# Chunked attention stage: one piece per step, one ring of three banks, one exponential of 1024 columns for both head parities

## The chip, the cores and the metric

The kernel runs as one program on the eight NeuronCores of one Trainium2 chip. The metric is the time on the device in microseconds (us), of the slowest core. TensorE does the matmuls, ScalarE the activations, VectorE and GpSimd elementwise work, and SyncE issues the DMAs. Every engine works through its own list of instructions in order and waits on semaphores for the others. SBUF is the working memory, and PSUM with eight banks of 512 fp32 columns takes the results of the matmuls.

## The reference, cut to what matters

One layer over x of 2 x 8192 x 1024 in fp32: a joint projection, chunked band attention (8 heads of 64), a gated delta rule (4 heads of 128), an output projection, and a feed-forward block.

```python
u = rms_norm(h, mix_norm_gain)
aq, ak, av, dqkv, dgate, da, db = split(u @ w_in)
# A: each chunk of 64 queries sees its own and the 8 previous chunks
q, k = rms_norm(aq, q_gain), rms_norm(ak, k_gain)          # per head
p = softmax(q @ k.T * Dh ** -0.5 + rel_bias[clipped distance])
o_att = rms_norm(p @ av, att_out_gain)
# B: gated delta rule over dqkv, giving o_dn
h = h + concat([o_att, o_dn]) @ w_out
h = h + square(relu(rms_norm(h) @ w_ff1)) @ w_ff2
```

## The kernel before

**Roles.** The four cores of each half of the chip take one batch row. Core c has role c % 4, given as (npre, nown) in blocks of 256 tokens: (2, 10), (10, 9), (20, 7) and (26, 6). It runs the delta rule over npre + nown blocks and writes the output of its nown blocks alone. So cores 0 and 4, 1 and 5, 2 and 6, 3 and 7 run the same program each, and NT, the number of query tiles of 128 tokens, is 20, 18, 14 and 12. Each role runs three stages with a barrier between them: the delta rule (its lines before 1200), the attention stage, which the change touches, and the feed-forward stage (from line 1640).

**Steps.** In the attention stage each engine has a function (`pe_att`, `act_att`, `dve_att`, `pool_att`, `sp_att`) that loops over the same steps a from A0 to A1. Query tile i has five score blocks r = 0 to 4 of 128 keys, and step a = 5i + r makes the scores of block r. In the order of TensorE's queue a step holds: the scores of step a (8 matmuls of 64 x 128, two banks, ps[0] for the even and ps[1] for the odd heads, with two bias matmuls of 512 columns ahead where r is 2 or more); a projection piece, if one is due (8 matmuls of 512 columns); the head norm of the piece of the step before, if it was k or q (one matmul of 512 columns into bank 7, `b7`); the values of step a-1 (8 matmuls of 65 columns into ps[2], ps[3]); at a % 5 == 3 the eight transposes of the finished tile through bank 7, at a % 5 == 4 and 0 the two halves of the output projection (8 matmuls each, bank ps[6]).

**Pieces.** ITEMS lists the projections by groups j of 512 tokens: 4 of k, 4 of q (not for j = 0) and up to 4 of v, for which the input is `uA[j % 2]`, reloaded from `u_keep` by `load_u` (1 MB, SyncE's queue). STEP places them. Before the change the pieces alternate between ps[4] and ps[5] and lie at base(j) + 3m // 2, two in three steps, with base(j) = 20 (j - 2). So groups 0 and 1 come at steps -36 to -4, ahead of the first scores. For role (26, 6) there are 44 pieces and 60 steps of scores. A k or q piece passes ScalarE's Square (L1418), the norm matmul (L1331), ScalarE's Ln (L1426) and Exp (L1428), and VectorE's product (`finish`, L1485, two steps after the piece), which frees its bank. A v piece is copied by VectorE one step after it (L1474).

**The rest of a step.** ScalarE takes the exponentials of the scores (`exps`, L1437), one activation of 512 columns for each parity into PT, and scores of the next step wait for both. GpSimd zeroes half a block of PT at a % 5 == 0 (L1562), which `values` of r = 0 waits for, and makes the output norm's small operations at a % 5 == 1. VectorE normalizes the heads at a % 5 == 0 (`out_heads`, L1494, L1498), scales them (L1523), copies the transposes (L1529) and adds the residual to both output halves (`residual`, L1506).

**Weights.** 65 to 69 pieces of weights pass through the stage for the attention and the feed-forward stage, each a DMA of 512 KB into one of three buffers stg (issued by SyncE when the third piece before it is converted) and a conversion. Three bias pieces (L1548), eight of Wout (L1551) and 24 of W1 (L1553, W1a) and some of W2 (L1555) are GpSimd's; the last 20 (index NEARLY on) are VectorE's (L1461, L1463). `conv_step` sets the step of each: the first 11 from step -30, the next to NEARLY spread from step -10 to AEND, two steps after the last piece, the last 20 from AEND + 1 to A1 - 4. SyncE's loop issues at each step first the loads of weights, then `load_u`, then the store of an output tile, then the load of a residual tile, each behind its own wait.

## Time and profile before

| | us |
|---|---|
| median of the three runs shown | 1713.82 |
| lowest and highest run | 1707.58, 1766.1 |
| the profiled execution | 1718.1 |
| its span (core 7, the slowest) | 1716.2 |
| spans of cores 0 and 4 | 1576.1, 1578.2 |
| TensorE busy in it | 1419.6 (83%) |
| ScalarE busy | 871.2 (51%) |
| VectorE busy | 820.2 (48%) |
| GpSimd busy | 652.4 (38%) |

The span is the time from the first to the last instruction of the slowest core. The rows further below come from this one execution. In a timeline each row is a run of equal instructions; a matmul's length holds its way through the array, so the distance of two starts, not the length, is what it takes of the engine. The granted clock is the share of TensorE's full speed that it was given in a stretch.

### The profile page before, as it was taken

Reading aid. Unit: us, or ns where it says so; the run is one execution under the profiler, and the core shown is the slowest. Engines: PE = TensorE matmul, PEld = TensorE weight load, DVE = VectorE, ACT = ScalarE, POOL = GpSimd, SP = SyncE. Lnnn points to the kernel's source line nnn. Section 1 sums busy time; section 2 is a strip of 40 time slices with the busy share of each in tenths; the row PEclk is TensorE's granted clock in tenths of the full one; section 3 lists DMA queues with packets and bytes.
Section 4 is the critical chain, followed back from the end, with each engine's and each line's share of the span. In section 5 each row is a group of like instructions: output and inputs, shape, how many; then the busy total and the mean of one; then the engine's idle time right before and its main releaser. Section 6 shows DMA issues by size and latency. Waiting matters only on the chain. (4 is left out here: it accounts for less than half of the span.)

```text
span 1716.2 us, 47586 instructions; the slowest of 8 cores (1576.1 to 1716.2 us)
## 1 busy us (share of the span) xinstructions
PE 1419.6 (83%) x17288; PEld 858.8 (50%) x17288; DVE 820.2 (48%) x1521; ACT 871.2 (51%) x1562; POOL 652.4 (38%) x970
## 2 busy tenths in 40 slices
PE   0678888898888888899999762777787499999998
PEld 0244555555555555555556551233343286776663
DVE  1447676767777676757566984223244200000000
ACT  2455666676676767666566552454444152332220
POOL 2433334443444334443433322977221062442240
PEclk9899999999999999999999875999899699999999
DMA  6634222222222223213010121655457410212001
GB/s 205 220 103 126 70 88 88 75 64 88 88 76 76 64 88 116 85 66 110 27 51 2 51 76 48 202 169 159 171 183 251 167 68 15 73 62 74 32 31 62
DMA packets 56981, 165.94 MB, mean 97 GB/s; under 512 B 6048, under 2 KB 6304, under 8 KB 55712
## 3 DMA queue, kind: packets, MB, share of 16 engines
q1 hardware_dynamic: 56736, 162.70, 29.7%
q8 instruction: 150, 2.46, 0.6%
q14 instruction: 95, 0.78, 0.2%
HBM read 145.90 MB, written 16.78 MB: 95 GB/s over the span
## 5 line engine op out<-in xcount | busy, mean ns | idle before, releaser
L569 PE MATMUL ps<-uT,WW 128*128 128x512 bf16 x1120 | 285.1, 385 | 15.3 <-ACT WW L684 15.3
L1786 POOL TENSOR_TENSOR aT<-rz 128x256 bf16<-128x256 f32 x192 | 117.6, 614 | 201.7 <-ACT rz L1732 201.5
L569 PEld LDWEIGHTS ps<-uT,WW 128*128 128x128 bf16 x1120 | 105.2, 99 | 134.6 <-issue 27.2
L583 PE MATMUL ps<-prw,dgw 128*128 128x512 bf16 x560 | 152.7, 397 | 14.9 <-ACT prw L723 13.5
L732 ACT ACTIVATE thb<-ps 128x512 f32<-128x512 f32 x152 | 90.7, 597 | 137.6 <-PE ps L583 137.1
L623 ACT ACTIVATE ABt<-ps 128x1024 bf16<-128x1024 f32 x128 | 130.8, 1022 | 50.9 <-PE ps L379 33.7
L1732 ACT ACTIVATE rz<-ps 128x256 f32<-128x256 f32 x192 | 73.4, 384 | 118.8 <-PE ps L1673 114.7
L1673 PE MATMUL ps<-nT,W1a 128*128 128x256 bf16 x1152 | 129.7, 276 | 1.3 <-ACT nT L1720 1.3
L1673 PEld LDWEIGHTS ps<-nT,W1a 128*128 128x128 bf16 x1152 | 114.0, 99 | 16.9 <-issue 1.7
L766 DVE TENSOR_TENSOR XY<-ps,XY 128x512 bf16<-128x512 f32 x160 | 109.5, 684 | 18.7 <-PE ps L407 17.8
L1098 POOL COPY prw<-prw 128x3 bf16<-128x3 bf16 x140 | 27.3, 195 | 233.1 <-PE ps L583 232.6
L1074 POOL TENSOR_TENSOR sqk<-ckT 128x512 bf16<-128x512 bf16 x64 | 76.6, 1197 | 99.7 <-DVE ckT L915 99.7
L915 DVE SCALAR_TENSOR_TENSOR cvT<-thb,ps 128x512 bf16<-128x512 f32 x64 | 44.0, 687 | 127.1 <-ACT thb L732 127.1
L992 POOL TENSOR_TENSOR KV<-KV,sc 128x512 bf16<-128x512 bf16 x64 | 66.6, 1041 | 93.7 <-ACT KV L643 93.7
L406 PEld LDWEIGHTS ps<-XY,ABt 64*64 64x64 bf16 x1280 | 53.2, 110 | 97.8 <-issue 97.2
L723 ACT ACTIVATE prw<-ps 128x512 bf16<-128x512 f32 x140 | 83.6, 597 | 35.2 <-PE ps L569 32.9
L406 PE MATMUL ps<-XY,ABt 64*64 64x64 bf16 x1280 | 70.0, 196 | 33.8 <-DVE XY L766 33.8
L1777 DVE TENSOR_TENSOR hr<-ps,hr 128x512 f32<-128x512 f32 x24 | 16.6, 691 | 162.4 <-PE ps L1688 162.4
L855 DVE TENSOR_TENSOR uT<-xTq,rbc 128x1024 bf16<-128x1024 f32 x62 | 92.8, 1498 | 1.0 <-DMA xTq<-xsT 0.6
L1325 PE MATMUL ps<-uA,WW 128*128 128x512 bf16 x224 | 61.8, 429 | 33.6 <-DMA uA<-u_keep 24.5
L643 ACT ACTIVATE KV<-ps 128x1024 bf16<-128x1024 bf16 x64 | 65.6, 1024 | 42.5 <-PE ps L476 42.4
L1437 ACT ACTIVATE PT<-ps 128x512 bf16<-128x512 f32 x100 | 54.2, 594 | 62.3 <-PE ps L1352 60.8
(258 smaller groups left out, 3496.7 us busy)
## 6 DMA issues: line engine op xcount, KB each, us to landing
xTq<-xsT SPq DMA_DIRECT2D x62, 512.0 KB, 4.0
stgA<-w_ff SPq DMA_DIRECT2D x58, 512.0 KB, 4.8
xtok<-xs SPq DMA_DIRECT2D x56, 512.0 KB, 3.7
cqT<-w_in SPq DMA_DIRECT2D x15, 512.0 KB, 6.5
xTq<-w_in SPq DMA_DIRECT2D x12, 512.0 KB, 3.9
xres<-xs SPq DMA_DIRECT2D x12, 512.0 KB, 5.4
out<-xres SPq DMA_DIRECT2D x12, 512.0 KB, 5.0
hn<-out SPq DMA_DIRECT2D x12, 512.0 KB, 4.3
```

What stands on the lines that cost most here:

```text
L406: e.matmul(ps[4][LO, c_:c_ + 64], lhsT=Q[LO, i, 0 if st == 5 else 1, h, :], rhs=X[LO, j, :], start=True, stop=True)
L569: m = e.matmul(bank[:, 0:512], lhsT=Wc(kt, c0, c0 + 128), rhs=U[:, kt, :], start=(kt == 0), stop=(kt == 7))
L583: m = e.matmul(ps[q % 2][:, 0:512], lhsT=dgw[:, p, j, :], rhs=prw[:, p, j:j + 512], start=(j == 0), stop=(j == 3))
L623: e.activation(out=ABt[l % 2][:].rearrange("p i a h c -> p (i a h c)"), in_=ps23[:, 0:1024], func=AF.Copy).then_inc(s_AB, 1)
L723: e.activation(out=prw[:, p, 3:515], in_=ps[q % 2][:, 0:512], func=AF.Copy).then_inc(s_prw, 1)
L732: e.activation(out=thb[NSI[q] % 2][:], in_=ps[q % 2][:, 0:512], func=AF.Tanh, scale=0.5).then_inc(s_th, 1)
L766: e.tensor_tensor(out=flat(X[:]), in0=ps[4][:, 0:512], in1=flat(X[:]), op=ALU.add).then_inc(s_XY, 1)
L855: e.tensor_tensor(out=uT[s % 2][:, 2 * i:2 * i + 2, :], in0=x_, in1=rbc[:].unsqueeze(1).to_broadcast([128, 2, 512]), op=ALU.mult).then_inc ...
L1074: e.tensor_tensor(out=sqk[:, p if p < 4 else p - 4, :], in0=src, in1=src, op=ALU.mult).then_inc(s_sq, 1)
L1673: m = e.matmul(ps[z % 4][:, 0:SBT], lhsT=W1c(kt, ft), rhs=nT[ob % 2][:, kt, :], start=(kt == 0), stop=(kt == 7))
L1732: e.activation(out=rz[z % 2][:], in_=ps[z % 4][:, 0:SBT], func=AF.Relu).then_inc(s_rz, 1)
L1786: e.tensor_tensor(out=aT[ob % 2][:, ft, :], in0=rz[z % 2][:], in1=rz[z % 2][:], op=ALU.mult).then_inc(s_aT, 1)
```

## The change

- **Banks.** ps[0] and ps[1] become the halves of one PSUM tensor ps01 of 1024 columns. `exps` takes both by one activation of 1024 columns into a joint tile PTB with one semaphore in place of two; PT is now a view of it.
- **One ring.** Projection pieces and output halves share three banks ps[4] to ps[6], and the one of step a takes ps[4 + a % 3]. `bank_free` waits for the one that used the bank last: three steps before, where each step has one.
- **Even steps.** The stage begins at step -14. Groups 0 and 1 (20 pieces) go out one per step, all k and q first, then v, so that six v pieces fall in steps 0 to 5. From group 2 on the order is q, k, v, and twelve pieces lie at base(j) + 6 + 5 (m // 3) + m % 3, thus at a % 5 of 1, 2 and 3; the output halves hold 4 and 0. In the role (26, 6) the last piece falls at step 43 where it was at 36.
- **Waits.** The first scores of a group wait for its q pieces, those of r = 4 for its k, and values for their own v piece.
- **Weights and loads.** The first 11 conversions start at step -14, the next spread from -3 to AEND (now 45 for the role (26, 6), 38 before; 83 and 75 for (10, 9); 63 and 55 for (20, 7)), the last 20 from there to A1 - 4. `load_u` of group j is issued at base(j) + 2, four steps ahead of its use as before.

```diff
@@ -71,10 +71,10 @@
...
         s_xfm = sems(root, "xfm0 xfm1")
-        ps01 = [root.enter_context(nc.psum_tensor(f"ps{i}", [128, 512], F32)) for i in range(2)]
+        ps01 = root.enter_context(nc.psum_tensor("ps01", [128, 1024], F32))
         ps23 = root.enter_context(nc.psum_tensor("ps23", [128, 1024], F32))
         ps47 = [root.enter_context(nc.psum_tensor(f"ps{i}", [128, 512], F32)) for i in range(4, 8)]
-        ps = ps01 + [ps23[:, 0:512], ps23[:, 512:1024]] + ps47
+        ps = [ps01[:, 0:512], ps01[:, 512:1024], ps23[:, 0:512], ps23[:, 512:1024]] + ps47
 
...
@@ -1230,7 +1230,8 @@
...
                 vaug = [SB(s1, f"vaug{i}", [128, 4, 8, 65], BF16) for i in range(3)]
-                PT = [[SB(s1, f"PT{p}_{i}", [128, 4, 128], BF16) for i in range(2)] for p in range(2)]
+                PTB = [SB(s1, f"PTB{i}", [128, 8, 128], BF16) for i in range(2)]
+                PT = [[PTB[i][:, 4 * p:4 * p + 4, :] for i in range(2)] for p in range(2)]
                 oatt = SB(s1, "oatt", [128, 512])
...
@@ -1247,27 +1248,36 @@
...
                     s1, "AS Apv Apz Arc Aoa Aon Aom Aor Act Apt Apw Axe")
-                s_xp = pair(s1, "Axp")
+                s_xp = sems(s1, "Axp")[0]
                 s_rl = pair(s1, "Arl")
...
 
-                A0, A1 = -36, 5 * NT + 9
+                A0, A1 = -14, 5 * NT + 9
 
                 def base(j):
-                    return 20 * (j - 2) if j else -36
+                    return 20 * (j - 2)
 
...
                 ITEMS, STEP = [], []
-                for j in range(NA):
-                    it = [("k", j, p) for p in range(4)]
-                    if j:
-                        it += [("q", j, p) for p in range(4)]
+                first = [("k", 0, p) for p in range(4)] + [("k", 1, p) for p in range(4)] + [("q", 1, p) for p in range(4)]
+                first += [("v", 0, p) for p in range(4)] + [("v", 1, p) for p in range(min(4, NT))]
+                for m, x_ in enumerate(first):
+                    ITEMS.append(x_)
+                    STEP.append(A0 + m)
+                for j in range(2, NA):
+                    it = [("q", j, p) for p in range(4)] + [("k", j, p) for p in range(4)]
                     it += [("v", j, p) for p in range(min(4, NT - 4 * (j - 1)))]
...
                         ITEMS.append(x_)
-                        STEP.append(base(j) + 3 * m // 2)
+                        STEP.append(base(j) + 6 + 5 * (m // 3) + m % 3)
+                INDEX = {x_: m for m, x_ in enumerate(ITEMS)}
+                PIECE = {a: m for m, a in enumerate(STEP)}
+                for i in range(NT):
+                    PIECE[5 * i + 9] = ("out", 2 * i)
+                    PIECE[5 * i + 10] = ("out", 2 * i + 1)
                 AT = {a: m for m, a in enumerate(STEP)}
+                ITEMS_AT = range(len(ITEMS))
                 NKQ = [sum(x_[0] != "v" for x_ in ITEMS[:m + 1]) for m in range(len(ITEMS))]
...
@@ -1290,9 +1300,9 @@
...
                     if w < NHEAD:
-                        return -30 + w
+                        return A0 + w
                     if w < NEARLY:
-                        return -10 + (w - NHEAD) * (AEND + 10) // (NEARLY - NHEAD)
+                        return -3 + (w - NHEAD) * (AEND + 3) // (NEARLY - NHEAD)
                     return AEND + 1 + (w - NEARLY) * (A1 - 4 - AEND) // (NW - NEARLY)
...
@@ -1309,14 +1319,22 @@
...
 
+                    def bank_free(a):
+                        last = max([c for c in PIECE if c < a and c % 3 == a % 3], default=None)
+                        if last is None:
+                            return
+                        if PIECE[last] in ITEMS_AT:
+                            e.wait_ge(s_it, PIECE[last] + 1)
+                        else:
+                            e.wait_ge(s_xe, PIECE[last][1] + 1)
+
                     def project(m):
                         kind, j, p = ITEMS[m]
-                        bank = ps[4 + m % 2]
+                        bank = ps[4 + STEP[m] % 3]
                         U = uA[j % 2]
-                        if p == 0 and kind == "k":
+                        if p == 0 and kind == ("k" if j < 2 else "q"):
                             e.wait_ge(s_ul[j % 2], 16 * (j // 2 + 1))
-                        if m >= 2:
-                            e.wait_ge(s_it, m - 1)
+                        bank_free(STEP[m])
                         for kt in range(8):
...
@@ -1337,10 +1355,11 @@
...
                         if r == 0 and i % 4 == 0:
-                            e.wait_ge(s_it, LASTI[j] + 1)
+                            e.wait_ge(s_it, INDEX["q", j, 3] + 1)
+                        if r == 4 and i % 4 == 0:
+                            e.wait_ge(s_it, INDEX["k", j, 3] + 1)
                         if n:
-                            e.wait_ge(s_xp[0], n)
-                            e.wait_ge(s_xp[1], n)
+                            e.wait_ge(s_xp, n)
                         if r >= 2:
...
@@ -1358,8 +1377,9 @@
...
                         V = vaug[(kb // 4) % 3]
-                        e.wait_ge(s_xp[0], n + 1)
-                        e.wait_ge(s_xp[1], n + 1)
+                        if i == 0 or r == 4:
+                            e.wait_ge(s_it, INDEX["v", kb // 4, kb % 4] + 1)
+                        e.wait_ge(s_xp, n + 1)
                         if r == 0:
...
@@ -1384,10 +1404,10 @@
...
                                 converted(e, NHEAD - 1)
-                        if 2 * i + half:
-                            e.wait_ge(s_xe, 2 * i + half)
+                        a_ = 5 * i + 9 + half
+                        bank_free(a_)
                         for kt in range(8):
-                            x_ = e.matmul(ps[6][:, 0:512], lhsT=catT[i % 2][:, kt * 128:(kt + 1) * 128], rhs=Wout[:, kt, half * 512:(half + 1) * 512],
+                            x_ = e.matmul(ps[4 + a_ % 3][:, 0:512], lhsT=catT[i % 2][:, kt * 128:(kt + 1) * 128], rhs=Wout[:, kt, half * 512:(half + 1) * 512],
                                           start=(kt == 0), stop=(kt == 7))
...
@@ -1415,7 +1435,7 @@
...
                             e.wait_ge(s_pn, c - 2)
-                        e.activation(out=sq[c % 2][:], in_=ps[4 + m % 2][:, 0:512], func=AF.Square).then_inc(s_sq, 1)
+                        e.activation(out=sq[c % 2][:], in_=ps[4 + STEP[m] % 3][:, 0:512], func=AF.Square).then_inc(s_sq, 1)
 
...
@@ -1433,8 +1453,7 @@
...
                             e.wait_ge(s_pv, n - 1)
-                        for par in range(2):
-                            e.activation(out=flat(PT[par][n % 2][:]), in_=ps[par][:, 0:512], func=AF.Exp, bias=(hmask if kb < 4 else 0.0)).then_inc(s_xp[par], 1)
+                        e.activation(out=flat(PTB[n % 2][:]), in_=ps01[:, 0:1024], func=AF.Exp, bias=(hmask if kb < 4 else 0.0)).then_inc(s_xp, 1)
 
...
@@ -1465,7 +1484,7 @@
...
                         kind, j, p = ITEMS[m]
-                        bank = ps[4 + m % 2]
+                        bank = ps[4 + STEP[m] % 3]
                         if kind == "v":
...
@@ -1503,7 +1522,7 @@
...
                         x_ = xres[i % 2][:, half * 512:(half + 1) * 512]
-                        e.tensor_tensor(out=x_, in0=ps[6][:, 0:512], in1=x_, op=ALU.add).then_inc(s_xe, 1)
+                        e.tensor_tensor(out=x_, in0=ps[4 + (5 * i + 9 + half) % 3][:, 0:512], in1=x_, op=ALU.add).then_inc(s_xe, 1)
 
...
@@ -1558,7 +1577,7 @@
...
                             for par in range(2):
-                                e.wait_ge(s_xp[par], a + 1)
+                                e.wait_ge(s_xp, a + 1)
                                 e.memset(PT[par][a % 2][0:64, :, 64:128], 0.0).then_inc(s_pz, 1)
...
@@ -1601,7 +1620,7 @@
...
                         for j in range(2, NA):
-                            if a == base(j) - 4:
+                            if a == base(j) + 2:
                                 e.wait_ge(s_pj, LASTI[j - 2] + 1)
...
                         i = (a - 11) // 5
```

## Rows read from the trace of the kernel before

**Rows 1.** Spans and granted clock of three cores
```profile
core 1: 1695.7 us, clock 0.947
...
core 6: 1699.8 us, clock 0.947
core 7: 1716.2 us, clock 0.942
```

**Rows 2.** Core 7 by window: length, busy us of PE, PEld, DVE, ACT, POOL; clock; DMA share; GB/s
```profile
1071.00:1132.00 61.00, 44.48 (x172) 17.03 (x173) 14.37 (x20) 22.50 (x37) 50.76 (x19) 0.92 0.67 220
1132.00:1200.00 68.00, 55.51 (x508) 27.28 (x510) 19.38 (x34) 38.37 (x70) 48.05 (x30) 0.95 0.48 142
1200.00:1281.00 81.00, 63.95 (x544) 30.77 (x540) 25.03 (x45) 37.41 (x72) 21.52 (x31) 0.92 0.53 174
1281.00:1331.00 50.00, 38.53 (x441) 19.87 (x440) 23.42 (x47) 24.14 (x48) 6.00 (x16) 0.97 0.76 248
1331.00:1347.00 16.00, 10.50 (x43) 3.98 (x41) 6.57 (x13) 0.72 (x2) 0.99 (x2) 0.68 0.31 116
```

**Rows 3.** Timeline of core 7, TensorE: start, length, line, [idle before <-releaser]
```profile
1105.46 0.38 PE L1331 MATMUL ps<-sqA,blk_bf 128*128 128x512 bf16 x1
1107.94 0.52 PE L1331 MATMUL ps<-sqA,blk_bf 128*128 128x512 bf16 x1 [2.10 <-ACT sqA L1418]
```

**Rows 4.** Timeline of core 7, GpSimd in the lead
```profile
1075.08 5.60 POOL L1548 TENSOR_TENSOR biasTb<-stgA,smallt 128x1024 bf16<-128x1024 f32 x3 [4.96 <-DMA stgA<-biasT]
...
1085.34 19.76 POOL L1551 TENSOR_SCALAR Wout<-stgA,smallt 128x1024 bf16<-128x1024 f32 x7 [1.09 <-DMA stgA<-w_out]
1105.07 22.57 POOL L1553 TENSOR_SCALAR W1a<-stgA,smallt 128x1024 bf16<-128x1024 f32 x8
```

**Rows 5.** Timeline of core 7, TensorE: a full step and an empty one
```profile
1188.18 1.89 PE L1390 MATMUL ps<-Wout,catT 128*128 128x512 bf16 x8
1190.00 0.40 PE L1352 MATMUL ps<-aqT,akT 64*128 64x128 bf16 x8
1190.33 1.90 PE L1322 MATMUL ps<-WW,uA 128*128 128x512 bf16 x8
1192.07 0.42 PE L1368 MATMUL ps<-vaug,PT 128*128 128x65 bf16 x8
1192.33 0.59 PE L1348 MATMUL ps<-biasTb,ident_bf 128*128 128x512 bf16 x2
1192.85 0.40 PE L1352 MATMUL ps<-aqT,akT 64*128 64x128 bf16 x8
...
1194.63 0.59 PE L1348 MATMUL ps<-biasTb,ident_bf 128*128 128x512 bf16 x2 [1.02 <-ACT PT L1437]
```

**Rows 6.** Timeline of core 7: SyncE's load of group 3 and the matmuls after it
```profile
1196.73 0.36 SPq L1579 DMA_DIRECT2D uA<-u_keep  x1
...
1204.93 3.57 PE L1325 MATMUL ps<-uA,WW 128*128 128x512 bf16 x8 [4.65 <-DMA uA<-u_keep]
```

**Rows 7.** Core 7: two waits of TensorE (timeline), two groups of VectorE
```profile
1161.66 0.38 PE L1377 MATMUL ps<-ident_bf,catA 128*128 128x128 bf16 x4 [0.92 <-ACT nrmA L1426]
...
1282.38 1.89 PE L1390 MATMUL ps<-Wout,catT 128*128 128x512 bf16 x8 [0.32 <-DVE xres L1506]
...
L1485 DVE SCALAR_TENSOR_TENSOR akT<-ps,smallt,nrmA 128x512 bf16<-128x512 f32 x16 | 11.8, 747 | 48.8 <-ACT nrmA L1428 48.8
...
L1529 DVE COPY catT<-ps 128x1024 bf16<-128x1024 bf16 x12 | 8.3, 691 | 29.5 <-PE ps L1379 29.5
```

**Rows 8.** ScalarE: a pair of exponentials (timeline), and a page group of 1024 columns
```profile
1289.37 1.08 ACT L1437 ACTIVATE PT<-ps 128x512 bf16<-128x512 f32 x2 [1.22 <-PE ps L1352]
...
L623 ACT ACTIVATE ABt<-ps 128x1024 bf16<-128x1024 f32 x128 | 130.8, 1022 | 50.9 <-PE ps L379 33.7
```

**Rows 9.** Core 2 by window, a stretch of its tail
```profile
1236.00:1246.00 10.00, 7.31 (x78) 3.60 (x80) 5.85 (x12) 4.95 (x10) 1.53 (x4) 0.96 0.97 266
```

**Rows 10.** Core 6 by window, its whole attention stage
```profile
950.00:1272.00 322.00, 249.59 (x2008) 117.18 (x2008) 104.79 (x186) 148.32 (x277) 130.52 (x105) 0.93 0.50 168
```

## The prediction

> **What bounds the kernel now.** I first looked at the spans of all cores [rows 1]: cores 0 and 4 end some 120 us before the next (the table of times above); cores 1, 6 and 7 stand for their pairs and lie within 21 us, and core 7 ends last. The time is therefore that of core 7, as long as its saving does not bring it below the next role; cores 3 and 7 run one program, 2 and 6 another, 1 and 5 a third. Next, the stretches of core 7's attention stage [rows 2]: it lasts from 1071.3 to 1347.2, 276 us. The stages before and behind it are left alone by the diff. So only these 276 us can change. They fall into a lead of 61 us before the first scores, 20 steps in 68 us, 20 in 81, 20 in 50, and a drain of 16.
>
> **The lead.** Today's 20 first projections go out as pairs in three steps. In the timeline of TensorE the second head norm of a pair starts 2.48 us after the first [rows 3], the idle time before it released by ScalarE's square: matmul, Ln, Exp, square is a loop. A pair costs 8 us, 4 per piece. Even steps keep a projection inside each turn of the loop, so a k or q piece costs 2.48. That gives 5.3 to the first norm (1076.6 less 1071.3, another instance of the same pair), 11 x 2.48 = 27.3, and 2.7 for the last Ln, Exp and VectorE's product: scores 0 could start at +35.3 (from 1071.3) in place of +60.7. The last six v pieces move behind it, into steps 0 to 5.
>
> GpSimd doesn't move up with it. Its order [rows 4] is bias from +3.8, Wout, which ends at +33.8, then 2.82 per W1 piece. Three W1 pieces (steps -3 to -1; in before eight) stand ahead of the memset of PT that values 0 waits for: 33.8 + 8.5 + 0.6 = +43. TensorE, ready at about +39.5, waits 3.5 us. This is where part of the gain turns into a new wait.
>
> Costs of a step come from one full and one empty step [rows 5]: scores 0.33, bias 0.52, a piece 1.74, values 0.26, an out half 1.82; a norm, one matmul of 512 columns, is 1.74/8 = 0.22, eight transposes take 0.44. From +43: values 0.26, three steps of 2.85, one of 2.33 make +54.1 for step 6. There q of group 2 needs uA. SyncE issues that load behind the conversion of the piece of step 2, two W1 pieces (and the issue) after the memset, at +49. In before, the load of group 3 took 8.2 us from issue to use, and TensorE stood 4.65 us for it [rows 6]. So it lands at +57.2, a wait of 3, and step 6 starts at +56.9.
>
> **A block of 20 steps with 12 pieces, 8 out halves.** Work: 20 x 0.33 + 12 x 0.52 + 20 x 0.26 + 12 x 1.74 + 8 x 1.82 + 8 x 0.22 + 4 x 0.44 = 57.1 us. Now the waits [rows 7]. The transposes wait 0.92 for Ln where a norm stands before them (3 tiles of 4): 2.8. With one ring of three banks, a piece needs the bank of three steps ago, which VectorE frees only after what it does first in that step. The second out half, which today waits for the residual of the first, starts 0.33 + 0.26 + 0.32 and 0.17 of small gaps after its end, 1.08, and a k/q product of 0.75 behind it makes 1.89. So the second out half waits 1.89 - 0.33 - 0.26 = 1.3 (3 tiles), the piece after it 1.89 - 0.33 = 1.56 (2 tiles), the first out half, behind catT (0.69, then 0.75), 0.55 to 0.77 (3 tiles). Sum 2.8 + 3.9 + 3.1 + 1.9 = 11.7, and the block 68.8. Before's waits in such a block were other ones (ScalarE's squares, empty steps, banks), and one without a load wait took 72 us. Group 3's load is queued on SyncE behind two W1 pieces that follow GpSimd's small operations of step 21: those end 3.6 into the step, the pieces at 9.3, the load lands 17.5 to 18 into it, and the four steps and more until its use take 14.2: 3.3 at step 26 (4.65 now). Two blocks: 140.9, and step 46 at +197.8. ScalarE's turn with both norms and a square is 1.02 + 1.83 = 2.85 plus sequencing, under the 3.1 of such a step, so it doesn't bound.
>
> **The wide exponential.** Two of 512 columns take 1.08 together since they overlap; one of 1024 was not run here, but an activation from a pair of banks with 1024 columns takes 1.02 [rows 8]. I take a saving of 0.06 per step, only where the step has no piece. The bounds are twice that, and a loss of as much, should the read of two banks that matmuls have just filled be slower than that row. ScalarE: Activation LUTs, in the section on what a table load costs, of the Trainium skill puts an activation at 186 ns plus 0.833 per column, with 93 ns of overlap back to back; that would be 1.13 against 1.04, an estimate of 0.09 saved, and the row decides. Merging the two semaphores costs nothing: both were awaited together.
>
> **Tail.** An empty step is 2.31 with its wait of 1.02 [rows 5]; it becomes 2.25. The second out half no longer waits 0.32, as its bank is another. So a tile takes 1.73 (step without bias), twice 2.25, and 2.93 and 2.41 with the out halves: 11.6; the rest of a tile at step 46 takes 9.2. The same sum for before gives 12.1 where four tiles took 50 us [rows 2], one of them partly at the lower clock, so I add 0.1 a tile: the 14 steps 46 to 59 (before: 20) take 32.7, and the drain begins at +230.5. The drain of 16 is as before [rows 2].
>
> The 20 late weight pieces now begin at step 46 in place of 39, one per step. With xres and out some 12.6 MB move until step 65. In the fullest stretch of the tail the engines were 97% busy at 266 GB/s [rows 9], so at most about 274 GB/s: 46 us, against 44 of chain. I take 3 us of delay; bounds 0 and 10 (a rate of 240). HBM Reference in the Trainium skill, in the section Specifications, gives about 358 GB/s per core; at that rate, an estimate of 35 us, the delay would be nothing.
>
> **Clock.** The granted clock in the five stretches is 0.92 to 0.97 and 0.68 in the drain. It falls to the lower of its two levels after idle or thin stretches: the piece after the 4.65 us wait took 3.57 in place of 1.90 [rows 6]. The new form has fewer thin steps, but two load waits and the GpSimd wait. I take 8 us in all outside the drain; bounds 0 and 14 (236 us at 0.94).
>
> Sum for core 7: 230.5 + 16 + 3 + 8 = 257.5, against 276: **18 us saved**, span 1716.2 to 1698. The profiled execution took 1718.1 (launch 1.9), so 1700; the median of the runs shown, 1713.8, lies 4 lower: **1696 us**.
>
> Other roles: in cores 2 and 6 [rows 10] two blocks, three tiles of a third and the lead give +254 for step 64, but their 20 late pieces are crammed in 12 steps: 11 MB at 274 is 40 us, 43 with the last residual, so 297 + 8 clock against 322: 17 saved, 1683. Cores 1 and 5 have three blocks and save about 29. Core 7 stays last.
>
> **Rivals.**
> A. The forecast, 1685 to 1707: chance 0.57.
> B. Gain taken back by the lead and the loads: if GpSimd, whose W1 pieces come every 1.26 steps in core 7, falls a piece behind at each memset, each block adds 3 to 5 us and loads come later still: with 11 to 20 us given back, 1707 to 1716. For it: GpSimd busy 48 of 68 us in the first stretch [rows 2]; against: 17 us tiles hold its 13.5. Chance 0.18.
> C. Slower than before: bank waits in series. If VectorE's order lets all five pieces of a tile wait 1.89 each (9.4) in place of 2.9 together, a tile costs 6.5 more, eight tiles 52 us: 1748. It decides from 18/8 = 2.3 us per tile on. Against: v pieces are freed in the step itself, and out halves by their own residual. Chance 0.10 in all.
> D. More than forecast: VectorE's in-order waits hide behind the piece and the clock stays up: 11.7 x 2 less half, 12, and the 8 of clock, make 1676 or below. Chance 0.15; for it, even steps leave no empty step until step 46.
> E. That the weights decide (a rate of 200 GB/s): 63 us for core 7's late pieces, +17, 1713; it lies in B.
>
> The range 1678 to 1714 leaves some 0.2 out. A measurement tells about 2% (34 us) from no change: faster by more takes 1680, D: 0.15; slower by more takes 1748, most of C: 0.08; within 2%: the rest, 0.77.
>
> **What would show it.** Core 7's first scores 34 to 38 us after its first projection; first PT memset at +42 to +44; a wait of TensorE on uA near step 6; waits of out halves and projections on VectorE's products of 1.3 and 1.6; steps 6 to 25 in 67 to 73 us; activation of 1024 columns near 1.02; norms of the lead 2.48 apart with a projection between two, and so idle time near 0.5 before each in place of 2.1; late-stage VectorE waits on DMA in cores 1, 2, 5, 6. Wrong if the block is over 75 us or under 64, or if another core ends last.

## The result, and the profile after

| | us |
|---|---|
| median of the changed kernel (4 runs, 1685.9 to 1691.3) | 1688.57 |
| median of before beside it (4 runs, 1707.6 to 1766.1) | 1713.13 |
| ratio | 0.9867, interval 0.9834 to 0.9901 |
| forecast | 1696 (1678 to 1714) |

The changed kernel is 24.6 us faster by these medians and 23 us (1.3%) by the ratio, inside the 2% called no change and outside its own noise. In some executions the cores of one half of the chip have a lower clock and the time is longer, as in the 1766.1 us above; the ratios, and the medians in the table of the experiments, leave these out. The profiled execution took 1685.89 us with a span of 1684.2. The spans of five cores of it:

```profile
core 1: 1658.1 us, clock 0.953
core 2: 1672.0 us, clock 0.951
core 3: 1684.2 us, clock 0.947
...
core 6: 1667.8 us, clock 0.951
core 7: 1681.1 us, clock 0.949
```

Cores 3 and 7 end last, as before [rows 1] and as forecast. Core 3 was the slowest this time. The windows of core 3's attention stage answer to [rows 2] (length, busy us of PE, PEld, DVE, ACT and POOL, granted clock, DMA share, GB/s): lead, steps 0 to 5, two blocks of 20 steps, 14 steps of tail, drain.

```profile
1072.00:1107.00 35.00, 31.73 (x124) 11.37 (x122) 9.01 (x13) 21.93 (x37) 29.97 (x12) 0.96 0.67 213
1107.00:1127.00 20.00, 17.06 (x135) 7.90 (x136) 3.98 (x7) 6.59 (x6) 18.79 (x11) 0.91 0.71 222
1127.00:1196.00 69.00, 59.37 (x561) 29.88 (x559) 25.84 (x49) 36.51 (x52) 49.78 (x32) 1.00 0.58 176
1196.00:1269.00 73.00, 60.41 (x550) 29.89 (x544) 24.32 (x46) 36.16 (x52) 23.48 (x34) 0.98 0.57 197
1269.00:1302.50 33.50, 27.28 (x302) 14.24 (x299) 18.11 (x33) 16.15 (x20) 3.87 (x10) 0.90 0.87 282
1302.50:1316.00 13.50, 8.33 (x42) 3.60 (x39) 8.17 (x16) 0.72 (x2) 1.12 (x2) 0.75 0.68 243
```

The stage takes 243.9 us on core 3 and 245.2 on core 7, to the last output half, where core 7 took 276 before and core 3 took 269.7. A second measure is less exposed to the stage ahead: from the first projection to the first matmul with W1 in the feed-forward stage (L1673 before, L1692 after) cores 3 and 7 need 291.0 and 297.3 in before, 266.4 and 267.6 after. The delta-rule stage, which the edit leaves alone, puts that start anywhere from 1065 to 1074 us between executions. So the 32 us between the two profiled spans overstate the change, and the medians and the stage's own length (27 on average) say it better.

**The lead.** TensorE of core 3, answering to [rows 3]: each norm, and the projection ahead of the next. The timelines below are of core 3 too, unless another is named.

```profile
1096.88 0.38 PE L1349 MATMUL ps<-sqA,blk_bf 128*128 128x512 bf16 x1 [0.22 <-ACT sqA L1438]
1097.25 1.89 PE L1343 MATMUL ps<-uA,WW 128*128 128x512 bf16 x8
1099.35 0.38 PE L1349 MATMUL ps<-sqA,blk_bf 128*128 128x512 bf16 x1 [0.22 <-ACT sqA L1438]
```

Norms stand 2.47 apart with one projection between them and 0.22 of idle time left. Scores 0 start 35.4 us after the first projection. Six v pieces moved behind them, so step 6 is the better mark: it begins at +55.6 on core 3 and +52.4 on core 7, in before at +76.7 and +77.8. From there to the last output half the two cores need 188.3 and 192.8 us, in before 193.0 and 198.1. So some 21 and 25 us of the gain lie ahead of step 6, and 5 behind it.

**The GpSimd wait.** Its queue, and TensorE's steps 1 and 2:

```profile
1105.21 8.48 POOL L1572 TENSOR_SCALAR W1a<-stgA,smallt 128x1024 bf16<-128x1024 f32 x3
1113.63 0.56 POOL L1581 MEMSET PTB<- 64x256 bf16 x2
```

```profile
1109.64 1.90 PE L1340 MATMUL ps<-WW,uA 128*128 128x512 bf16 x8
1114.33 0.42 PE L1388 MATMUL ps<-vaug,PTB 128*128 128x65 bf16 x8 [2.79 <-POOL PTB L1581]
...
1115.45 3.47 PE L1340 MATMUL ps<-WW,uA 128*128 128x512 bf16 x8
```

The memsets start when the third W1 piece ends, at +41.9. Values 0 go out at +42.6, 2.79 us of idle time behind GpSimd, and the piece after them runs at the lower of the clock's two levels: 3.47 in place of 1.90 [rows 5].

**The loads.** TensorE at steps 6 and 26, and between them two issues of SyncE, the load of a weight piece and that of group 3:

```profile
1128.52 1.89 PE L1343 MATMUL ps<-uA,WW 128*128 128x512 bf16 x8 [0.80 <-DMA uA<-u_keep]
...
1190.82 0.33 SPq L1612 DMA_DIRECT2D stgA<-w_ff  x1
1191.55 0.33 SPq L1598 DMA_DIRECT2D uA<-u_keep  x1
...
1199.78 2.47 PE L1343 MATMUL ps<-uA,WW 128*128 128x512 bf16 x8 [3.62 <-DMA uA<-u_keep]
```

The wait at step 26 is 3.62 (4.65 in [rows 6]), the one at step 6 0.80; on core 7 they are 3.91 and 1.86. The load of group 3 belongs to step 22, whose scores start at 1184.61. It is issued 6.9 us later, right behind the weight load that waits for a W1 conversion, and takes 8.2 us to its use, as in before.

**Bank waits.** Steps 8 to 11, where the first tile is finished, answering to [rows 7]:

```profile
1137.54 0.38 PE L1397 MATMUL ps<-ident_bf,catA 128*128 128x128 bf16 x4 [0.74 <-ACT nrmA L1446]
...
1139.21 0.38 PE L1349 MATMUL ps<-sqA,blk_bf 128*128 128x512 bf16 x1 [0.29 <-DVE catT L1548]
...
1143.31 1.89 PE L1410 MATMUL ps<-Wout,catT 128*128 128x512 bf16 x8 [0.98 <-DVE aqT L1504]
...
1146.80 1.89 PE L1343 MATMUL ps<-uA,WW 128*128 128x512 bf16 x8 [1.27 <-DVE aqT L1504]
```

The transposes wait for Ln, the norm for the copy of the transposes, the second out half and the next projection for VectorE's product. In steps 6 to 25 such waits are 0.74 and 0.98 three times, 1.27 and 0.29 twice and 0.55 once, 8.8 us together.

**The wide exponential.** Minimum, median and longest duration of its two forms:

```profile
L1456 ACT ACTIVATE PTB<-ps x50: 1012/1023/1024, 1123.0 to 1300.8; 128x1024 bf16<-128x1024 f32 x50
L1456 ACT ACTIVATE PTB<-ps,smallt x10: 1105/1113/1115, 1107.6 to 1160.4; 128x1024 bf16<-128x1024 f32 x10
```

It takes 1.02 us, as in [rows 8], and 1.11 where the mask's bias comes from memory; TensorE's wait in an empty step is 0.96 in place of 1.02 [rows 5].

**The drain.** TensorE behind step 60:

```profile
1302.84 1.89 PE L1410 MATMUL ps<-Wout,catT 128*128 128x512 bf16 x8
1308.38 0.59 PE L1397 MATMUL ps<-ident_bf,catA 128*128 128x128 bf16 x4 [3.66 <-DVE catA L1542]
...
1310.56 5.09 PE L1410 MATMUL ps<-Wout,catT 128*128 128x512 bf16 x16 [1.16 <-DVE catT L1548]
```

The same transposes on core 7, and in before the transposes and the last output half of core 7:

```profile
1303.97 0.38 PE L1397 MATMUL ps<-ident_bf,catA 128*128 128x128 bf16 x4 [5.11 <-DVE catA L1542]
```

```profile
1337.01 0.59 PE L1377 MATMUL ps<-ident_bf,catA 128*128 128x128 bf16 x4 [2.61 <-DVE catA L1523]
...
1343.73 3.47 PE L1390 MATMUL ps<-Wout,catT 128*128 128x512 bf16 x8 [1.01 <-DVE xres L1506]
```

The last two output halves run without a gap between them, where before the last waited 1.01 for the residual. In return the wait for catA is longer, 3.66 and 5.11 in place of 2.61. Core by core the drain is a little shorter: 13.8 and 15.9 us on cores 3 and 7 before, 13.1 and 15.4 now.

**The tail of core 6**, TensorE and then VectorE, and its windows:

```profile
1228.06 0.58 PE L1397 MATMUL ps<-ident_bf,catA 128*128 128x128 bf16 x4 [6.19 <-DVE catA L1542]
...
1233.63 5.59 PE L1410 MATMUL ps<-Wout,catT 128*128 128x512 bf16 x16 [4.57 <-DVE catT L1548]
```

```profile
1229.96 0.69 DVE L1482 CAST uA<-stgA 128x1024 bf16<-128x1024 f32 x1 [2.05 <-DMA stgA<-w_ff]
1232.09 0.69 DVE L1482 CAST uA<-stgA 128x1024 bf16<-128x1024 f32 x1 [1.43 <-DMA stgA<-w_ff]
```

```profile
1200.00:1210.00 10.00, 4.55 (x59) 2.22 (x57) 5.32 (x11) 4.27 (x6) 1.30 (x4) 1.00 0.91 301
1210.00:1220.00 10.00, 7.22 (x44) 3.50 (x45) 3.04 (x5) 1.02 (x1) 0.00 (x0) 0.52 0.93 302
```

The last conversions wait 1 to 2 us each for their load, with up to 302 GB/s shortly before, and TensorE stands 6.2 and 4.6 us for copies that lie behind them in VectorE's queue. Scores of step 64 came 252.6 us after the first projection and the last residual after 296. The forecast was 254 and 297 and, with its 8 us for the clock, 305.

### The profile page after: what moved, and what is told of

The parts are those of the page before. It is cut to its first block and busy times, and to the rows that moved or that the text cites. A ratio compares the mean times of both kernels' runs of the same rounds, so it can differ in the third digit from the quotient of the medians.

```text
span 1684.2 us, 47426 instructions; the slowest of 8 cores (1529.9 to 1684.2 us)
## 1 busy us (share of the span) xinstructions
PE 1411.7 (84%) x17288; PEld 856.8 (51%) x17288; DVE 820.6 (49%) x1521; ACT 865.9 (51%) x1502; POOL 652.4 (39%) x970
## 3 DMA queue, kind: packets, MB, share of 16 engines
q8 instruction: 148, 2.42, 0.6%
## 5 line engine op out<-in xcount | busy, mean ns | idle before, releaser
L1805 POOL TENSOR_TENSOR aT<-rz 128x256 bf16<-128x256 f32 x192 | 117.7, 615 | 198.5 <-ACT rz L1751 198.1
L583 PE MATMUL ps<-prw,dgw 128*128 128x512 bf16 x560 | 151.5, 394 | 14.4 <-ACT prw L723 13.1
L623 ACT ACTIVATE ABt<-ps 128x1024 bf16<-128x1024 f32 x128 | 130.7, 1021 | 50.9 <-PE ps L379 34.3
L1692 PE MATMUL ps<-nT,W1a 128*128 128x256 bf16 x1152 | 128.2, 274 | 1.3 <-ACT nT L1739 1.3
L1692 PEld LDWEIGHTS ps<-nT,W1a 128*128 128x128 bf16 x1152 | 113.1, 98 | 16.2 <-issue 1.7
L406 PE MATMUL ps<-XY,ABt 64*64 64x64 bf16 x1280 | 70.0, 196 | 33.7 <-DVE XY L766 33.7
L643 ACT ACTIVATE KV<-ps 128x1024 bf16<-128x1024 bf16 x64 | 65.5, 1024 | 41.9 <-PE ps L476 41.9
L915 DVE SCALAR_TENSOR_TENSOR ckT<-thb,ps 128x512 bf16<-128x512 f32 x64 | 43.8, 684 | 84.7 <-ACT thb L732 84.7
L583 PEld LDWEIGHTS ps<-prw,dgw 128*128 128x128 bf16 x560 | 50.4, 101 | 66.7 <-issue 35.2
```

The source lines that it names most:

```text
L406: e.matmul(ps[4][LO, c_:c_ + 64], lhsT=Q[LO, i, 0 if st == 5 else 1, h, :], rhs=X[LO, j, :], start=True, stop=True)
L583: m = e.matmul(ps[q % 2][:, 0:512], lhsT=dgw[:, p, j, :], rhs=prw[:, p, j:j + 512], start=(j == 0), stop=(j == 3))
L623: e.activation(out=ABt[l % 2][:].rearrange("p i a h c -> p (i a h c)"), in_=ps23[:, 0:1024], func=AF.Copy).then_inc(s_AB, 1)
L915: e.scalar_tensor_tensor(out=dst, in0=thb[NSI[q] % 2][:], scalar=1.0, in1=ps[q % 2][:, 0:512], op0=ALU.add, op1=ALU.mult).then_inc(s_si, 1)
L1692: m = e.matmul(ps[z % 4][:, 0:SBT], lhsT=W1c(kt, ft), rhs=nT[ob % 2][:, kt, :], start=(kt == 0), stop=(kt == 7))
L1805: e.tensor_tensor(out=aT[ob % 2][:, ft, :], in0=rz[z % 2][:], in1=rz[z % 2][:], op=ALU.mult).then_inc(s_aT, 1)
```

## The experiments

The theory: on TensorE's path the gain is made in the lead (a norm loop of 2.5 us per piece in place of 3.5 to 4), and the rest stands in series behind VectorE's order, GpSimd's first memset and SyncE's loads; the wide exponential is worth little. Ratios are against before on the same chip; the changed kernel stands at 0.9867 and, repeated, at 0.9864. "Stage" is the length from the first projection to the first matmul with W1 on cores 3 and 7, in one profiled execution; the changed kernel has 266.4 and 267.6 there, before 291.0 and 297.3.

| kernel | median us | ratio (interval) | stage us |
|---|---|---|---|
| changed, again | 1688.33 | 0.9864 (0.9839 to 0.9890) | 268.4, 265.2 |
| wide exponential alone | 1709.78 | 0.9984 (0.9970 to 0.9998) | 292.3, 294.1 |
| changed, two exponentials | 1685.55 | 0.9851 (0.9824 to 0.9878) | 271.2, 266.0 |
| before, even lead, two banks | 1744.83 | 1.0199 (1.0165 to 1.0233) | 323.0, 323.3 |
| changed, old lead | 1709.30 | 0.9982 (0.9962 to 1.0002) | 286.9, 291.2 |
| changed, residual wait | 1690.66 | 0.9890 (0.9848 to 0.9932) | 269.4, 269.7 |
| changed, product first | 1674.51 | 0.9772 (0.9734 to 0.9810) | 256.6, 256.0 |
| changed, early load | 1678.32 | 0.9835 (0.9750 to 0.9919) | 262.4, 263.1 |
| changed, W1 later | 1679.70 | 0.9826 (0.9770 to 0.9882) | 261.4, 256.5 |
| the last three together | 1663.26 | 0.9717 (0.9681 to 0.9754) | 245.9, 244.2 |
| changed, short late loads | 1681.97 | 0.9827 (0.9803 to 0.9851) | 266.8, 269.5 |

**The wide exponential, alone and taken back.** In before (the tensors ps01 and PTB and the single semaphore come with it, as in the change):

```diff
...
-    for par in range(2):
-        e.activation(out=flat(PT[par][n % 2][:]), in_=ps[par][:, 0:512], func=AF.Exp, ...).then_inc(s_xp[par], 1)
+    e.activation(out=flat(PTB[n % 2][:]), in_=ps01[:, 0:1024], func=AF.Exp, ...).then_inc(s_xp, 1)
```

> The kernel before with only the exponential of 1024 columns (one PSUM tensor, one activation, one semaphore). Theory A (the wide exponential saves the overlap-corrected difference, about 0.06 us, and only in steps without a piece): some 20 empty steps of core 7 save 0.06 each, so 1 to 2 us, 1712 against 1713. Rival (it is a main part of the gain: 0.17 us in each of 60 steps, or its single release frees TensorE later and costs): 1703, or above 1720. In the trace the activation should take 1.02 to 1.05 us and the wait of an empty step 0.96 in place of 1.02.

In the changed kernel, the other way:

```diff
-    e.activation(out=flat(PTB[n % 2][:]), in_=ps01[:, 0:1024], func=AF.Exp, ...).then_inc(s_xp, 1)
+    for par in range(2):
+        x_ = e.activation(out=flat(PTB[n % 2][:, 4 * par:4 * par + 4, :]), in_=ps[par][:, 0:512], func=AF.Exp, ...)
+    x_.then_inc(s_xp, 1)
```

> The changed kernel with two activations of 512 columns again (the semaphore after the second). Theory A: 1 us slower than the changed kernel, 1689 to 1691. Rival (with even steps ScalarE is nearly full, so the narrow pair costs in every step): 60 x 0.1 to 0.17, 1695 to 1699.

Alone it gains 0.16% (about 2.7 us, interval 0.3 to 5). Taken back, it costs nothing that can be measured: 0.9851 against 0.9867 and 0.9864. TensorE's wait in an empty step is 0.96 in the first run and 1.02 again in the second. Both agree with theory A; the rivals, 10 us one way or the other, fall. The wide exponential contributes 0 to 3 us, at most 5.

**Even steps without the third bank.** In before:

```diff
-                A0, A1 = -36, 5 * NT + 9
+                A0, A1 = -20, 5 * NT + 9
...
-                    return 20 * (j - 2) if j else -36
+                    return 20 * (j - 2) if j else -20
...
-                        STEP.append(base(j) + 3 * m // 2)
+                        STEP.append(base(j) + 3 * m // 2 if j > 1 else -20 + 8 * j + m)
...
-                        return -30 + w
+                        return -20 + w
```

> The kernel before, with its first 20 pieces in 20 successive steps but still on two banks. Theory A (even steps need the third bank: a k or q piece then waits for the product of the piece two before, whose norm comes only after the last projection, 1.74 + 0.22 + 2.5 = 4.5 us per piece): lead of 60 to 68 us, time 1713 to 1720, no gain. Rival (even spacing alone does it): 2.5 per piece, lead of 45 to 50, 1700 or below.

No gain, but far more loss than either said: 34 us. TensorE in its lead:

```profile
1076.13 1.89 PE L1325 MATMUL ps<-uA,WW 128*128 128x512 bf16 x8 [2.42 <-DVE akT L1485]
...
1080.65 1.89 PE L1325 MATMUL ps<-uA,WW 128*128 128x512 bf16 x8 [2.42 <-DVE akT L1485]
...
1108.95 2.94 PE L1325 MATMUL ps<-uA,WW 128*128 128x512 bf16 x8 [2.47 <-DVE akT L1485]
```

A piece takes 4.52 us, as theory A has it, with 2.42 of it behind the product of the piece two before. What it left out is the clock: later pieces last 2.3 to 3.5 us, and the lead came to 83 and 91 us on cores 3 and 7. The matmuls and waits of the lead, all counted as at the full level, make about 70 us (an estimate from this trace), so the lower level cost some 13 and 21. Before's pairs (3.5 to 4 us per piece) were the better order for two banks. The third bank is not the only difference from the changed kernel: this one keeps the old order of k, q and v and has all 20 pieces ahead of the scores. What ties the loss to the banks is the wait of 2.42 for VectorE's product, which the changed kernel's lead does not have.

**The old lead in the changed kernel.**

```diff
-                A0, A1 = -14, 5 * NT + 9
+                A0, A1 = -30, 5 * NT + 9
-                    STEP.append(A0 + m)
+                    STEP.append(A0 + 3 * m // 2)
```

> The changed kernel, with its first 20 pieces spaced as in before (two in three steps, all ahead of step 0). Theory A (most of the gain is made in the lead): scores start 60 us after the first projection in place of 35, steps 0 to 5 are empty and cost 13 us in place of 20, so 18 to 20 us are lost: 1706 to 1709. Rival (the even steps of the blocks carry the gain): 3 to 8 us lost, below 1697.

Measured 1709.3, 21 us above the changed kernel. The first scores come at +58.4 (core 3), step 6 at +72.6 in place of +55.6. Most of the gain hangs on the lead, that is on its even spacing together with the six v pieces that move behind the first scores; the two were not separated. What is left is 0.2%, with an interval that holds no change, or 5 us in stage length.

**Residual wait.** Each out half waits again for the half before it:

```diff
                         bank_free(a_)
+                        if 2 * i + half:
+                            e.wait_ge(s_xe, 2 * i + half)
```

> The changed kernel, with each output half waiting again for the residual of the half before, as in before. Theory A (a part of the saving that the forecast had kept as a drain of 16 us is that the second out half no longer waits for the first one's residual: 0.32 us in each tile of the tail, 0.8 and 1.0 in the drain): 2 to 4 us slower than the changed kernel. Rival (the drain is set by the wait for catA and catT, not by this): under 1 us.

In the trace of core 7 the gaps are back:

```profile
1294.75 1.89 PE L1412 MATMUL ps<-Wout,catT 128*128 128x512 bf16 x8 [0.32 <-DVE xres L1527]
...
1306.81 1.89 PE L1412 MATMUL ps<-Wout,catT 128*128 128x512 bf16 x8 [0.76 <-DVE xres L1527]
...
1319.14 1.89 PE L1412 MATMUL ps<-Wout,catT 128*128 128x512 bf16 x8 [1.01 <-DVE xres L1527]
```

The stage is 2.7 us longer on average (269.6 against 266.8). The medians differ by 2.3 us and the ratios by 4.5, but the intervals overlap, so only the trace and the stage support theory A. The wait for catA is shorter again (2.93 on core 7), so in the drain a part of what the gaps cost comes back there.

**Product first.** In `dve_att`, the product of the k or q piece of step a-2 moves ahead of `out_heads`, the copy of the transposes and `residual`:

```diff
                     for a in range(A0, A1):
+                        m = AT.get(a - 2)
+                        if m is not None and ITEMS[m][0] != "v":
+                            finish(m)
                         for w in CONVERT.get(a, []):
...
-                        for x_ in (1, 0):
-                            m = AT.get(a - 1 - x_)
-                            if m is not None and (ITEMS[m][0] == "v") == (x_ == 0):
-                                finish(m)
+                        m = AT.get(a - 1)
+                        if m is not None and ITEMS[m][0] == "v":
+                            finish(m)
```

> The changed kernel with VectorE's product of a k or q piece moved to the start of its step, ahead of the head normalization, the copy of the transposes and the residual. Theory A (the waits of 0.98 and 1.27 us before out halves and projections come from the order in VectorE's queue): they vanish, 5 to 6.5 us per block of 20 steps, so core 7 saves 10 to 13 us: 1676 to 1679. Rival (the norm's own chain through ScalarE sets these waits): under 3 us, 1686 or more.

1674.5, 14 us less than the changed kernel (its ratio says 16), and the stage lost 11. TensorE at steps 10 and 11, as in the fence on bank waits:

```profile
1152.46 0.40 PE L1371 MATMUL ps<-aqT,akT 64*128 64x128 bf16 x8
1152.79 0.43 PE L1388 MATMUL ps<-vaug,PTB 128*128 128x65 bf16 x8
1153.06 1.89 PE L1410 MATMUL ps<-Wout,catT 128*128 128x512 bf16 x8
1154.88 0.40 PE L1371 MATMUL ps<-aqT,akT 64*128 64x128 bf16 x8
1155.21 1.90 PE L1343 MATMUL ps<-uA,WW 128*128 128x512 bf16 x8
...
1190.86 3.57 PE L1343 MATMUL ps<-uA,WW 128*128 128x512 bf16 x8 [6.24 <-DMA uA<-u_keep]
```

No wait is left before the out half or the projection, while the transposes still wait 0.74 for Ln. So those waits were VectorE's order, not the norm's chain. The last line shows what the faster steps ran into: the wait for the load at step 26 grew from 3.6 to 6.2 us (5.5 on core 7), so the order alone is worth more than the stage shows here.

**Early load.**

```diff
-                            if a == base(j) + 2:
+                            if a == (2 if j == 2 else base(j) - 6):
```

> The changed kernel with the load of uA for groups 3 and up issued eight steps earlier in SyncE's queue. Theory A (the 3.6 us wait at step 26 comes from two W1 conversions that the issue is queued behind): the wait and the slow matmuls after it go, 4 to 5 us: 1684. Rival (it is the transfer itself, slowed by the weights' loads): below 2 us.

The load wait at step 26 is gone, and the stage is 4 us shorter. The ratio (0.9835) is 5 us better than the changed kernel's, with a wide interval, so the stage length carries the verdict: the late issue sets this wait. An issue eight steps earlier would hide a slow transfer too, so against the rival speaks the changed kernel's own trace: the transfer took the 8.2 us that it took in before, and the issue came 6.9 us into its step, behind the weight loads.

**W1 later.** `conv_step` starts the pieces after the first 11 at step 1, not -3:

```diff
-                        return -3 + (w - NHEAD) * (AEND + 3) // (NEARLY - NHEAD)
+                        return 1 + (w - NHEAD) * (AEND - 1) // (NEARLY - NHEAD)
```

> The changed kernel with no W1 conversion ahead of step 0 (they begin at step 1). Theory A (GpSimd's three W1 pieces ahead of the first memset hold up the first values): values 0 are issued at +38 to +40 in place of +42.6, the slow matmuls behind the wait go too, and step 6 begins 4 to 5 us earlier: 1684. Rival (the load of uA for group 2 sets step 6 anyway): 1 us or nothing, 1688.

GpSimd on core 3 now waits for the exponential and not the reverse:

```profile
1106.74 0.56 POOL L1581 MEMSET PTB<- 64x256 bf16 x2 [4.15 <-ACT PTB L1456]
```

Values 0 go out at +39.6 and step 6 begins at +50.9, 4.7 earlier, with no wait for uA. Theory A holds for core 3. On core 7, which the wait had delayed less, step 6 begins only 1.2 earlier. The ratio is 7 us better and the stage 8 us shorter, more than this wait explains; on core 7 the wait for the load at step 26 was smaller too (1.61 in place of 3.91).

**All three.**

> The three edits together: VectorE's product first, the early load, W1 from step 1. Theory A (they are waits in series on TensorE's path): the sum, 18 to 22 us, 1667 to 1671, if cores 2, 3, 6 and 7 stay within reach of each other. Rival (what one frees the other waits for, or the late weights come to bound the tail): under 14 us, 1675 or more, with VectorE waiting for DMA in the tail.

1663.3 us, 50 below before and 25 below the changed kernel. That is over the 18 to 22 expected; in stage length it is 22. The three edits alone gave 11, 4 and 8 us of stage against the changed kernel's 267.0, and together 22, about their sum, as waits in series would. This is the best kernel of the study. Cores 3 and 7 still end last, with spans of 1660.3 and 1659.9 us; core 6 has 1650.2.

**Short late loads.** The last 20 loads bring a quarter of their piece, so the feed-forward stage works with wrong weights; what is timed is the same work with less to load:

```diff
+                        if w >= NEARLY:
+                            e.dma_start(out=stg[w % 3][:, 0:256], in_=src[:, 0:256]).then_inc(s_wl[w % 3], 16)
+                        else:
                             e.dma_start(out=stg[w % 3][:], in_=src).then_inc(s_wl[w % 3], 16)
```

> The changed kernel, with only a quarter of each of the last 20 weight pieces loaded (the rest of the piece holds old data, so the feed-forward stage works on wrong weights; all instructions stay). Theory A (the late weights bound the tail of cores 2 and 6, and of 1 and 5, where 20 pieces lie in 12 steps, and cost cores 3 and 7 about 2 us): cores 1, 2, 5 and 6 end 10 to 13 us earlier, cores 3 and 7 1 to 3 us, the time of the slowest 1686. Rival (VectorE's own conversions crowd the tail): cores 1, 2, 5, 6 gain under 4 us.

```profile
core 1: 1636.6 us, clock 0.960
core 2: 1654.2 us, clock 0.955
core 3: 1682.6 us, clock 0.949
...
core 5: 1639.5 us, clock 0.959
core 6: 1655.0 us, clock 0.955
core 7: 1683.4 us, clock 0.951
```

Cores 1, 2, 5 and 6 end 9 to 16 us earlier than in the repeated changed kernel (its spans there: 1650.5, 1670.0, 1651.9, 1664.0), so the crowded late loads do cost their tails that much. Cores 3 and 7 did not gain in their stage (266.8 and 269.5 against 268.4 and 265.2). From step 46 to the last output half they took 47.2 and 46.4 us here, and 46.9, 49.1, 47.0 and 47.7 in the two profiled executions of the changed kernel, so there the late loads cost about 1 us. Yet the median of the time is 6 us lower, more than either theory said (0.9827 against 0.9864, with intervals that overlap). Where the other 5 us come from stays open. The repetition of the changed kernel, whose expectation was

> The changed kernel again, as the yardstick for the other two on the same chip: 0.985 to 0.988 of before.

came out at 0.9864.

## Why the prediction was right, and where it missed

Time by time, for the last role. As in the forecast, the wait for uA at step 6 is counted ahead of step 6 and not in the blocks:

| step | forecast | core 3 | core 7 |
|---|---|---|---|
| scores 0 | +35.3 | +35.4 | +36.0 |
| values 0, behind GpSimd | +43 | +42.6 | +41.1 |
| wait for uA at step 6 | 3 | 0.80 | 1.86 |
| step 6 | +56.9 | +56.4 | +54.3 |
| wait for uA at step 26 | 3.3 | 3.62 | 3.91 |
| two blocks with that wait | 140.9 | 140.5 | 141.8 |
| 14 steps of tail | 32.7 | 33.9 | 33.7 |
| drain | 16 | 13.1 | 15.4 |
| late weights, on top | 3 | in the rows above | in the rows above |
| clock, on top | 8 | in the rows above | in the rows above |
| sum | 257.5 | 243.9 | 245.2 |

The mechanism was right: the lead carries the gain, and the three new waits (GpSimd, loads, VectorE's products) are where the forecast put them. The stage came out 13.6 us shorter than forecast on core 3, from four terms that were all too large.

- **Waits in the blocks and at step 6**: some 5 us too high. The waits of 0.74, 0.98, 1.27, 0.29 and 0.55 stand where the prediction put 0.92, 1.3, 1.56, 0.55 and 0.77, so a block has 8.8 us of them and not 11.7, and the load at step 6 made TensorE wait 0.80 and not 3. A block without its load wait took 67.6 (forecast 68.8), as small gaps of about 1.7 us, which the sum left out, take a part back.
- **Clock**: about 5 us where 8 were put on top. The slow matmuls cost 1.6 us after the GpSimd wait, 1.5 after the load wait, and in the tail twice about 0.9 (a tile with such a patch took 12.44, the next 11.58). The rows agree with the forecast only because this cost lies inside them and the waits were smaller. In its first block the changed kernel held the full level throughout (1.00), where before had 0.92 to 0.95 [rows 2].
- **Late weights**: 3 us were put on core 7, and the short loads show about 1. On cores 2 and 6 the same rate was used for 20 pieces in 12 steps. There the time from step 64 to the last residual was forecast right (43 us), while the stage with its 8 us of clock was put at 305 and took 296.
- **Drain**: "as before" was 16, that of core 7. The 3 us that the table has for core 3 are mostly the other core: core by core the drain fell by 0.8 and 0.5 only. The prediction had noted that an out half no longer waits for the residual in a tile of the tail, and did not carry that to the last two tiles, where the waits were 0.76 and 1.01; a longer wait for catA took most of it back.
- **The wide exponential**: 1.02 us and nearly no gain, as forecast; the row decided rightly over the estimate of 1.04.
- **The signs**: the first memset came at +41.9 (core 3) and +40.4 (core 7), just ahead of the +42 to +44 named, and the idle time left before a norm was 0.22 and not 0.5. The other signs were met, save the bank waits above. The 8 us given for a pair of the old lead is the longest of its pairs, which stood 7.0 to 8.0 apart; nothing in the sum hangs on it.
- **Rivals**: C, bank waits in series, does not hold (the tile shown waits 3.3 us together, not 9.4). D, a smaller wait and a higher clock, is where the result leans. B and E fall for core 7. As forecast, cores 3 and 7 stay last; cores 1 and 5 saved 37.6 and 46.5 us of span in the profiled executions, not 29, which nothing here depends on.

So the forecast 18 us came out as 24.6 by the medians. Of the 14 us that the stage was off they show only half, and that is luck: the profiled execution of before, against which the sum was made, was 4.3 us slower than the median that the forecast was taken from, and that of the changed kernel, the fastest of its four, 2.7 faster than their median.

## What to carry to other kernels

Where a chain through three engines paces a stage, put one piece of independent work in each turn, and give it enough buffers that no piece waits for the end of the chain. Even spacing on two banks lost 34 us, and with three, and six v pieces moved behind the first scores, it made most of the gain. Then read what stands in front of the release in each engine's queue: three edits of order alone, with no work removed, gave as much again as the change itself.

## What the runs showed of the hardware

- The even order on two banks, idle 2.4 to 2.5 us ahead of each piece, brought the lower clock level again and again (pieces of 2.3 to 3.6 us in place of 1.9; granted clock 0.82 and 0.76 in two stretches of core 3's lead). Its lead was 83 and 91 us where 60 to 68 were expected from the waits alone.
- One activation of 1024 columns over two banks takes 1.02 us, with a bias from memory 1.11; two of 512 take 1.08 together [rows 8]. Merging them is worth only what the two do not already overlap. ScalarE: Activation LUTs in the Trainium skill, in the section What ACT_TABLE_LOAD costs, has 186 ns plus 0.833 ns per column, and some 93 ns more where the bias is read through a pointer. By it the two would take 1.04 and 1.13 us, as an estimate; both measured figures are lower.
- With late loads, xres and out together core 6 moved 301 and 302 GB/s at 91% and 93% of its DMA time, above the 274 that [rows 9] were taken to allow. VectorE was busy for 5.3 and 3.0 of the 10 us and stood 4.6 and 3.3 of them waiting for loads of weights. The 358 GB/s per core of HBM Reference in the Trainium skill, in the section Specifications, was not reached in these windows.
